# Rotary lane swap moved from TensorE to VectorE, and TensorE's drains replaced by increments on products

**Profiler page.** How to read it: one execution, slowest core, us unless ns; L and a number is a source line. 1 busy time by engine, 2 the same in 40 slices (tenths; PEclk the granted TensorE clock), 3 DMA queues, 4 the chain that set the end, 5 groups by cost and what they waited for, 6 DMA issues and landing times.

```text
span 1025.2 us, 14213 instructions
## 1 busy us (share of the span) xinstructions
PE 813.2 (79%) x4124; PEld 528.8 (52%) x4125; DVE 355.2 (35%) x808; ACT 214.0 (21%) x513; POOL 107.9 (11%) x157
## 2 busy tenths in 40 slices
PE   3799999879996679989508999987899757899820
PEld 2675555545875544545207655554568754445400
DVE  1101103554275712121165021235426682222227
ACT  0320012543001112222114101034430101222220
POOL 0310000000010101012044000000100101100021
PEclk9899999995996889999858999989999768999965
DMA  9962296483243699798276323226620349983241
GB/s 375 382 246 83 82 391 274 189 347 164 82 165 144 265 418 426 259 419 307 77 273 254 123 100 115 90 97 265 265 89 1 117 171 404 424 355 132 82 143 62
DMA packets 39510, 221.89 MB, mean 216 GB/s; under 512 B 4976, under 2 KB 5808, under 8 KB 22544
## 3 DMA queue, kind: packets, MB, share of 16 engines
q1 hardware_dynamic: 19008, 155.50, 38.2%
q0 software_dynamic: 11952, 49.17, 13.1%
q10 hardware_dynamic: 8480, 16.33, 4.4%
HBM read 193.65 MB, written 27.33 MB: 216 GB/s over the span
## 4 chain that ended last, share of the span: by engine, by line
PE 59%; issue 11%; DVE 10%; DMA 6%; PEld 6%; PEldq 3%; ACT 2%; POOL 2%; ACTq 1%; DVEq 0%; SPq 0%; POOLq 0%
PE psum L518 18%; PE psum L656 7%; PE psum L515 7%; PE psum L665 6%; PE psum L603 4%; PE psum L686 3%; PEld psum L603 3%; DMA big<-in_weights 3%; PE psum L697 3%; PE psum L467 2%; PE psum L634 2%; PE psum L623 2%; DMA big<-in_experts 2%; PE psum L481 2%; PEldq L589 1%
## 5 line engine op out<-in xcount | busy, mean ns | idle before, releaser
L518 PE MATMUL psum<-big 128*128 128x384 f32 x576 | 191.1, 487 | 2.0 <-issue 2.0
L518 PEld LDWEIGHTS psum<-big 128*128 128x128 f32 x576 | 108.5, 190 | 76.1 <-issue 6.4
L665 PE MATMUL psum<-big,shared 128*64 128x256 f32 x576 | 69.6, 396 | 22.3 <-issue 20.0
L603 PE MATMUL psum<-big 128*128 128x256 f32 x384 | 83.9, 380 | 2.0 <-ACT big L1000 1.8
L603 PEld LDWEIGHTS psum<-big 128*128 128x128 f32 x384 | 72.6, 190 | 13.0 <-issue 3.3
L1584 DVE TENSOR_SCALAR shared<-shared 128x128 f32<-128x128 f32 (+1 forms) x28 | 7.0, 251 | 208.1 <-ACT shared L1071 208.1
L656 PE MATMUL psum<-big,shared 128*128 128x512 f32 x160 | 71.0, 597 | 8.4 <-issue 8.4
L515 PE MATMUL psum<-big 128*128 128x256 f32 x288 | 69.1, 401 | 8.1 <-DMA big<-in_weights 4.4
L467 PE MATMUL psum<-const,big 128*128 128x128 f32 x160 | 33.5, 324 | 47.5 <-ACT big L885 28.3
L665 PEld LDWEIGHTS psum<-big,shared 128*64 128x64 f32 x576 | 46.3, 142 | 42.2 <-issue 26.7
L515 PEld LDWEIGHTS psum<-big 128*128 128x128 f32 x288 | 57.3, 202 | 18.5 <-issue 6.8
(11 more groups left out here) (242 smaller groups left out, 948.8 us busy)
## 6 DMA issues: line engine op xcount, KB each, us to landing
big<-in_weights SPq DMA_DIRECT2D x80, 1024.0 KB, 7.6
big<-in_experts SPq DMA_DIRECT2D x22, 2048.0 KB, 15.3
big<-in_experts SPq DMA_DIRECT2D x22, 1024.0 KB, 12.0
moe_rows<-ln_b POOLq DMA_DIRECT2D x3, 3584.0 KB, 26.8
moe_rows<-shared ACTq DMA_DIRECT2D x20, 256.0 KB, 5.3
moe_rows<-shared ACTq DMA_DIRECT2D x36, 128.0 KB, 7.3
ln_b<-in_ln POOLq DMA_DIRECT2D x4, 1024.0 KB, 6.4
gate_b<-mod_rows POOLq DMA_DIRECT2D x4, 1024.0 KB, 7.7
```

The source lines that it names most:

```text
L518: ins = pe.matmul(bank(name)[:, 0:T], w[piece][:, k, part * P:(part + 1) * P], hT[:, k, :], start=(k == 0), stop=(k == KC - 1))
L603: ins = pe.matmul(y[:, 256 * n:256 * n + 256], mix[:, k, t * P:(t + 1) * P], w[:, k, :], start=(k == 0), stop=(k == KC - 1), skip_group_ch ...
L665: ins = pe.matmul(psD[HALF * j:HALF * j + HALF, 0:DE], xT[:, k * P:k * P + HALF], w[:, 2 * DE * k + DE * j:2 * DE * k + DE * j + DE], star ...
```

**Timings so far.**

| | us |
|---|---|
| median of 3 runs | 1034.42 |
| lowest and highest of them | 1017.95, 1038.12 |
| the profiled execution | 1027.08 |
| its span, first to last instruction | 1025.2 |
| PE busy in it | 813.2 (79%) |
| DVE busy | 355.2 (35%) |
| ACT busy | 214.0 (21%) |
| POOL busy | 107.9 (11%) |

**Task.**

```python
def _rope_1d(x, pos):
    half = x.shape[-1] // 2
    ...
    x1, x2 = x[..., :half], x[..., half:]
    return jnp.concatenate([x1 * cos - x2 * sin, x2 * cos + x1 * sin], axis=-1)

def _axial_rope(x):
    ...
    return jnp.concatenate([_rope_1d(x[..., :half], t // GRID_W),
                            _rope_1d(x[..., half:], t % GRID_W)], axis=-1)

def _layer(x, cond, attn_fn, ...):
    shift1, scale1, gate1, shift2, scale2, gate2 = _modulation(cond, w_mod, b_mod)
    h = _layer_norm(x) * (1 + scale1) + shift1
    na_q, na_k, na_v, sc_b, sc_c, sc_x, da_q, da_k, da_v = _in_proj(h, w_in)
    o_na, o_da, ctx_state = attn_fn(na_q, na_k, na_v, da_q, da_k, da_v)
    o_sc = sc_b * _short_conv(sc_c * sc_x, sc_conv_w, sc_conv_b)
    y = jnp.einsum('blm,md->bld', jnp.concatenate([o_na, o_sc, o_da], axis=-1), w_out)
    x = _post_norm(x, gate1 * y, ln1_g, ln1_b)
    h = _layer_norm(x) * (1 + scale2) + shift2
    x = _post_norm(x, gate2 * _moe(h, w_router, b_router, w1, w3, w2), ln2_g, ln2_b)
```

**Change tried.** The lane swap leaves PE. DVE now reads the projected tile from SBUF, multiplies it by a sine table of the opposite sign, multiplies the tile itself by the cosine, exchanges the lanes of the first product with a shuffle within groups of 32 partitions, and adds: four DVE instructions for three, and no PSUM slot.

On PE the last product now adds to `full` itself. The weight item that this product finished is noted as `unreleased`, and the first product of whatever comes next (`release_with`) adds to `ring_free`. Of an item that is not the last of its vector or output tile, the last product still releases it. Two drains stay, and they now add to `ring_free` behind a product that has added to `full` or `mod1_full`: behind the last output tile and behind the first modulation vectors. Behind the third tile of a head the product adds to `full`, no longer to `av_done`; ACT and POOL, which counted `av_done`, wait by `await_attended` for `full` there.

```diff
@@ projection_order, psum_plan
         order.append(("proj", KEY0 + n))
-        if 0 < n <= ROPES:
-            order.append(("rope", n - 1))
...
-        jobs.append((name, "DE"[name[1] % 2] if name[0] == "rope" else "BCA"[at % 3]))
-        at += name[0] != "rope"
+        jobs.append((name, "BCA"[at % 3]))
+        at += 1
...
+        def await_attended(eng, L, i):
+            kind, h, t = STEPS[i]
+            if t == 2:
+                await_product(eng, L, ("out", kind, h))
+            else:
+                eng.wait_ge(av_done, 2 * (N_STEPS // 3 * L + i // 3) + t + 1)
...
+            unreleased = [0]
+            def release_with(ins):
+                if unreleased[0]:
+                    ins.then_inc(ring_free, unreleased[0])
+                    unreleased[0] = 0
             def transposes(name, n, src):
                 for k in range(n):
                     ins = pe.transpose(out[:, k * P:(k + 1) * P], src(k), ident)
+                    if k < n - 1:
+                        release_with(ins)
                 produced(ins, name)
             def mod_vector(L, v):
...
-                pe.drain().then_inc(full[plan[("mod", v)][0]], 1)
+                produced(column_groups(bank(("mod", v))[:, 0:256], range(4),
+                                       lambda g: item(L, MODS0 + 4 * (v - 2) + g)), ("mod", v))
+                unreleased[0] = 1
@@ column_groups
-                        if k == KC - 1:
+                        if k == KC - 1 and n < len(groups) - 1:
                             ins.then_inc(ring_free, 1)
@@ project
+                    if k == 0:
+                        release_with(ins)
+                produced(ins, name)
                 if part == (TILES if n < KEY0 else 2) - 1:
-                    ins.then_inc(ring_free, 1)
-                    pe.drain().then_inc(full[plan[name][0]], 1)
-                else:
-                    produced(ins, name)
-            def rope(L, c):
-                await_read(pe, L, ("proj", KEY0 + c))
-                claim(pe, L, ("rope", c))
-                src = kT[:, c, :] if c < 4 else qT[:, c - 4, :]
-                ins = pe.matmul(bank(("rope", c))[:, 0:LAT], swap, src[:, P:P + LAT], start=True, stop=True)
-                produced(ins, ("rope", c))
+                    unreleased[0] = 1
@@ attend
-                ins.then_inc(av_done, 1)
                 if t == 2:
-                    pe.drain().then_inc(full[plan[name][0]], 1)
+                    produced(ins, name)
+                else:
+                    ins.then_inc(av_done, 1)
@@ out_proj
-                    if t == 2:
+                        if k == 0:
+                            release_with(ins)
+                    if t == 2 and n == 1:
+                        ins.then_inc(y_half, 1)
+                        unreleased[0] = 1
+                    elif t == 2 and n < 3:
                         ins.then_inc(ring_free, 1)
-                    if t == 2 and n == 1:
-                        pe.drain().then_inc(y_half, 1)
+                produced(ins, name)
                 if t == 2:
-                    pe.drain().then_inc(full[plan[name][0]], 1)
-                else:
-                    produced(ins, name)
+                    pe.drain().then_inc(ring_free, 1)
@@ DVE
-                for c in range(8):
-                    name = ("rope", c)
-                    await_product(dve, L, name)
+                for c in range(ROPES):
+                    await_read(dve, L, ("proj", KEY0 + c))
                     src = (kT[:, c, :] if c < 4 else qT[:, c - 4, :])[:, P:P + LAT]
-                    ins = tt(wide[:, 0:LAT], bank(name)[:, 0:LAT], sin_t, ALU.mult)
-                    read_out(ins, name)
+                    link(tt(wide[:, 0:LAT], src, sin_t, ALU.mult))
                     link(tt(src, src, cos_t, ALU.mult))
-                    tt(src, src, wide[:, 0:LAT], ALU.add).then_inc(roped, 1)
+                    link(dve.stream_shuffle(wide[:, LAT:2 * LAT], wide[:, 0:LAT], [lane ^ 16 for lane in range(32)]))
+                    tt(src, src, wide[:, LAT:2 * LAT], ALU.add).then_inc(roped, 1)
```

More of the change, by code:

```diff
@@ L471, in mod_vector @@
                 claim(pe, L, ("mod", v))
-                column_groups(bank(("mod", v))[:, 0:256], range(4), lambda g: item(L, MODS0 + 4 * (v - 2) + g))
-                pe.drain().then_inc(full[plan[("mod", v)][0]], 1)
+                produced(column_groups(bank(("mod", v))[:, 0:256], range(4),
+                                       lambda g: item(L, MODS0 + 4 * (v - 2) + g)), ("mod", v))
+                unreleased[0] = 1
             def column_groups(out, groups, items):
@@ L482, in column_groups @@
                                         start=(k == 0), stop=(k == KC - 1), skip_group_check=True)
-                        if k == KC - 1:
+                        if k == KC - 1 and n < len(groups) - 1:
                             ins.then_inc(ring_free, 1)
+                return ins
             def first_mods(items, waves):
-                column_groups(ps_mod1[:, 0, :], range(4), items)
-                for groups in waves:
-                    column_groups(ps_mod1[:, 1, :], groups, lambda g: items(4 + g))
-                pe.drain().then_inc(mod1_full, 1)
+                column_groups(ps_mod1[:, 0, :], range(4), items).then_inc(ring_free, 1)
+                for groups in waves[:-1]:
+                    column_groups(ps_mod1[:, 1, :], groups, lambda g: items(4 + g)).then_inc(ring_free, 1)
+                column_groups(ps_mod1[:, 1, :], waves[-1], lambda g: items(4 + g)).then_inc(mod1_full, 1)
+                pe.drain().then_inc(ring_free, 1)
             def first_mods_T(layer):
@@ L545, in score @@
                                         kT[r, KCH["dak"] + h, keys], start=True, stop=True)
+                        if m == 0:
+                            release_with(ins)
                 else:
@@ L978, in probT_out @@
                     if i >= 2:
-                        act.wait_ge(av_done, N_STEPS * L + i - 1)
+                        await_attended(act, L, i - 2)
                     read_out(act.activation(probT[:, i % 2, 0:n, :],
@@ L1695, in _ @@
                 pool.dma_start(gate_b[:, :, :], mod_d[:, 0, :].partition_broadcast(P)).then_inc(gate1_in, 16)
-                pool.wait_ge(av_done, N_STEPS * (L + 1))
+                await_attended(pool, L, N_STEPS - 1)
                 stop_here(pool, "pool")
@@ L1781, in _constants @@
     c[:, C_COS:C_COS + LAT] = np.cos(ang)
-    c[:, C_SIN:C_SIN + LAT] = np.where((j % 32 < 16)[:, None], -np.sin(ang), np.sin(ang))
+    c[:, C_SIN:C_SIN + LAT] = np.where((j % 32 < 16)[:, None], np.sin(ang), -np.sin(ang))
     qc, kc = p % GRID_W, np.arange(GRID_W)
```

3 lines of the change are left out of this document (removed).

**Effect.** New time over old: 0.9663, so faster.

The changed kernel takes 989.07 us (median of 10 runs, 982.33 to 993.87), the kernel before 1032.99 in the same comparison (10 runs, 1015.65 to 1042.85). The medians are 44 us apart. The ratio is 0.9663, with a 95% interval of 0.9602 to 0.9725; it leaves out runs more than 1.5% above the fastest of their kernel, which of the kernel before is its upper part, so it is nearer to 1 than the ratio of the medians (0.957). The profiled execution took 986.89 us, its span is 984.9, its mean granted clock 0.915 (before: 1027.08, 1025.2 and 0.906). So the profiled executions are 40.2 us apart, where the prediction's sum was 26.1. The predicted 1004 was 15 too high, and 989 lies 1 us inside the lower end of its range.

What follows compares the result with a forecast made beforehand. PE bounds the key projection and takes turns with DVE and ACT in attention. Savings of 19.4 + 4.6 + 1.5 + 0.6 = 26.1 us give 1001 from the profile, 1008 from the median; 1004 taken, range 988 to 1020.

Steps and rivals of the forecast that it cites:

- Term 1: Key projection: eight rotary products (3.4 us) and nine drains (5.0) go, 8.4 us a layer.
- Term 2: Value projection: three drains between its four products go, 1.3 us a layer.
- Terms 3 and 4: Attention: drains ahead of eight modulation vectors go, 0.57 each, 4.6 us; behind `na` heads, five of eight count, 1.5 us.
- Term 5: Last output tile: the drain in its middle goes, 0.3 us each, 0.6 in all.
- The shuffle: DVE's lane swap in the key projection: taken at 0.5 us, between 0.425 and 2.5, hidden at no cost; other estimate 0.3.
- Rival A: Attention: PE empties itself at tile-shape changes, so drains there cost nothing of their own; 20.0 us saved, 1010; chance 0.15.
- Rival C: Before the scores: slow shuffle makes DVE the bound; PE waits beyond 10.1 us a rotary, 1050 at 13; chance 0.03.
- Rival D: Whole change: the drains did not really go, only the rotary products' 3.4 us a layer is left; 1023; chance 0.02.
- rival B: Clock in the `na` heads: falls in both layers, 1013, chance 0.12; in neither, with fewer PE pauses, 995, chance 0.08.
- the middle: Whole time: 1004 taken between 1001 from the profiled execution and 1008 from the median, 7 above that execution.

Runs made afterwards that it cites:

- e6: Changed kernel with the drains behind the `da` heads and the attention vectors put back, none behind the `na` heads; median 994.8 us.
- e5: Changed kernel with only the drains behind the `na` heads put back; median 1000.6 us.
- e8: Changed kernel with each shuffle issued 10 times, same result; one execution, 992.15 us.
- e7: Changed kernel with each shuffle issued 26 times, same result; one execution, 1066.77 us.
- e3: Kernel before with only the attention drains, behind heads and vectors, replaced as in the changed kernel; median 1014.8 us.
- e4: Changed kernel with the attention drains, behind heads and vectors, put back; median 999.8 us.
- e9: Kernel before without the drains behind its `na` heads, all other drains kept; median 1015.8 us.
- e2: Changed kernel with the lane swap still a rotary product on PE, drains gone as in the changed kernel; median 998.9 us.
- e11: Changed kernel with the first pass pair of each `na` head's last step issued three times; median 997.3 us.

**Why the prediction came out as it did.**

**Term 1** (8.4 a layer) measured 8.45, in both parts: 3.66 for the rotary products (3.4 expected), 5.00 for the nine drains (5.0). **Term 2** (1.3 a layer) measured 1.2 in layer 1; layer 0 has 2.3, of which the clock is a part (granted 0.93 over the stretch before, 0.95 after). **Terms 3 and 4** give 2.9 in layer 1 (four vectors at 0.57, two heads at 0.30); it is 2.75 there, and apart they are 2.3 (e6) and 0.46 (e5). The vectors start 0.45 after the last two passes and not the 0.3 expected. **Term 5** (0.3 a tile) shows as an output projection 0.37 shorter in each layer (42.05 to 41.68). **The shuffle**, taken at 0.5 between bounds of 0.425 and 2.5, takes 0.436 (more than the 0.3 of the prediction's other estimate) and is hidden, and even ten of them are (e8). At equal clock the change is worth 1019.1 - 989.7 = 29.4 us, 3 more than the sum, which is about what the two lines are good to.

**Rival A** is out: a change into the shape 128*32 without a drain takes 0.45 from the last two passes to the vector (186.35 to 186.80), 0.13 more than into the scores, where 0.93 stood with a drain and 0.90 stands again in e6. Two passes with the same shape behind them take about 0.22 (four take 0.45, from 185.90 to 186.35), so the change of shape has 0.1 us into the scores and 0.2 into the vectors. The Trainium skill, TensorEngine Tiling (Array Packing), section "Key Properties", says that changing the tiling mode drains the engine. If it does, the trace prices this at one to two tenths of a microsecond, and an instruction that drains explicitly at 0.3 (`na` heads) to half a microsecond (vectors) more. **Rival C** had the price of PE's wait right to 3% (29.6 a layer in e7 against 30.4), but not that of POOL's late fill, and the shuffle of 10 us that it needs is 23 times what one takes. **Rival D** is out: 5.00 of the key projection's 8.45 are drains.

**Where it was wrong: the clock, rival B.** The prediction gave 0.08 to the case that the clock falls in neither layer's `na` heads, "since PE has fewer pauses", at 995, and held against it that the pauses are half a microsecond each and "no row ties the drop to a drain, which both layers have". That step failed: one profile of a kernel in which the clock falls in one layer of two can't show what ties it. The runs do: with the attention drains gone the median clock rises from 0.900 to 0.911 with the rest of the kernel as before (e3), and with them put back it falls from 0.913 to 0.905 (e4, six runs). Nearly every profile has a lower-level stretch near the start of attention. A later one stands in four of the seven profiles with drains in attention (before, e4, e5, e9) and in none of after, e2, e3, e8 and e11: layer 0's attention takes 72.95 to 74.29 us in after, e2, e3 and e8, and 74.87 to 85.36 in the kernels with drains. e7 shows that a drain isn't needed: there the clock is low behind waits of 15 and 22 us for DVE. The median clock rises from 0.900 to 0.913, worth 10.8 us at 8.3 per 0.01; with the 29.4 that makes 40.2, and the medians of the table are 40.1 apart. The single fall of 9 us was priced about right (in the kernel before layer 0's attention is 8.4 longer than layer 1's); it was the chance that was wrong.

**The second error is the middle.** Of the 1004, 3 us came from the median of the kernel before, 7 above its profiled execution, as if that distance stayed. It doesn't: the scatter of the kernel before is the clock's, 30 us wide, and with the pauses goes most of it: 11.5 us. The distance between profiled execution and median is part of what the change acts on. That 989 still lies in the range is in part luck: the lower end was meant for a lowest run with the better clock (995 less 9, which is 986 and not 988), and the median of ten runs came out there.

The Trainium skill, TensorE: Matmul & The Clock Gate, section "A second HAM failure mode: psum-queue depth-cycling", tells of a kernel in which short idles of PE between groups of products made the clock swing between its levels. This case agrees in part: PE's idles ahead of the later falls in attention (before, e4, e5, e9) are 0.2 to 1.1 us, and drains make some of them; but a fall comes in some runs only, and lasts 7 to 24 us. The page's idles come with the use of PSUM, these from drains and from waits for DVE and ACT.

What stays open is why a fall comes in one run and not in the next, how a drain brings it about some microseconds later, and why e11's median is 7 us over the changed kernel's terms with no fall in attention.

**What to carry to other kernels.**

An engine that is busy for 97% of a stretch can still be paying for drains: count them, as measured here, take 0.5 us for each between dense products and 0.3 to 0.6 at a change of shape, and let a product report the result and the next first product release the buffer. Where the list of runs shows times that fall in line with the mean clock, split a difference into what the instructions cost at equal clock and what the clock gives, and ask of each short pause in a stretch with many waits whether the clock survives it. Such a gain can be larger than the pause itself, shows first in the spread of the runs, and one profile can miss it. When an instruction comes later, ask too what it releases on other engines: in e7 the fill that a late rotary holds back costs PE 15 us.

**What the runs showed of the hardware that was not expected.**

- With eight drains of 0.2 to 0.4 us idle put back into a program of a millisecond, the median clock is 0.901 (e5, six runs) and not 0.913, and the median time 11 us longer, though the drains' own cost is 0.5 a layer.
- A shuffle of 128x256 in 32-bit takes 436 ns, as much as a product of two inputs of that shape (425), with a load of its lane table ahead of it that takes 14 ns. In a linked row the next one starts 0.48 us later.
- A change of PE's tile shape without a drain costs 0.1 us from 128\*128 into 128\*64 products, and 0.2 into the 128\*32 products of the vectors (0.45 for two passes that take 0.22 where the shape stays).
